# One decoder block on eight cores: the order of the halo and the last head pair at the attention's end, exps released per 256 logits, and the first down weight's split on GpSimd

## The diff under test

Six edits, none of which adds or removes arithmetic:

1. `low_on_vector`: the low part of `d` 0 is made by GpSimd, between that of `uu` 2 and the addition of L1297, and VectorE's `low("d", 0)` is gone.
2. The logits' semaphore counts each instruction of 256 logits where it counted a block of two, and `exps` waits for one at a time.
3. ScalarE does the exponentials of pair 7's first block ahead of the halo's.
4. TensorE transposes pair 7's first block ahead of the halo's probabilities.
5. VectorE's copy of pair 6's second block (`prob_out(PAIRS - 2)`) moves ahead of the halo's copies and of `inverse`.
6. VectorE does both divisions of the pairs 6 and 7 first, and then both low parts.

```diff
 def low_on_vector(u):
-    return (kind == "d" and i < NF - LATE) or (kind in ("o", "g") and i % 2 == 1) or (kind, i) in (("q", 1), ("ug", 0))
+    return (kind == "d" and 0 < i < NF - LATE) or (kind in ("o", "g") and i % 2 == 1) or (kind, i) in (("q", 1), ("ug", 0))
...
             def turn_prob_block(j, b):
-                pe.wait_ge(logits_ok, TB * (j + 1))
+                pe.wait_ge(logits_ok, TB * KV * (j + 1))
...
             turn_prob(PAIRS - 2)
+            turn_prob_block(PAIRS - 1, 0)
             halo_turn_prob()
-            turn_prob_block(PAIRS - 1, 0)
             halo_weigh_v()
...
-            def exps(j):
-                for b in range(TB):
-                    sc.wait_ge(logits_ok, j * TB + b + 1)
+            def exps(j, first=0, end=TB):
+                for b in range(first, end):
                     for h in range(KV):
+                        sc.wait_ge(logits_ok, (j * TB + b) * KV + h + 1)
                         last = sc.activation(prob[j % 2][:, b * KV + h, :], prob[j % 2][:, b * KV + h, :], ACT.Exp, scale=-1.0,
...
             exps(PAIRS - 2)
+            exps(PAIRS - 1, 0, 1)
             halo_exps()
-            exps(PAIRS - 1)
+            exps(PAIRS - 1, 1, TB)
...
                     for h in range(KV):
-                        last = ve.tensor_tensor_reduce(prob[j % 2][:, b * KV + h, :], bank[B_S[j % 2][h]][:, b * 2 * P:(b + 1) * 2 * P],
...
-                    last.then_inc(logits_ok, 1)
+                        ve.tensor_tensor_reduce(prob[j % 2][:, b * KV + h, :], bank[B_S[j % 2][h]][:, b * 2 * P:(b + 1) * 2 * P],
...
+                                                ALU.add, ALU.min, negm[:, j % 2, b, h:h + 1]).then_inc(logits_ok, 1)
...
             sum_sink(PAIRS // 2 - 1)
+            prob_out(PAIRS - 2)
             ve.wait_ge(h_turned, 1)
...
             inverse(PAIRS // 2 - 1)
-            prob_out(PAIRS - 2)
             ve.wait_ge(h_pv, 1)
...
             for i in (PAIRS - 2, PAIRS - 1):
                 divide_o(i)
+            for i in (PAIRS - 2, PAIRS - 1):
                 low_o(i)
             low("o", 1)
...
-                if BEHIND <= f + 1 <= NF - LATE - 1 + BEHIND:
+                if BEHIND < f + 1 <= NF - LATE - 1 + BEHIND:
                     low("d", f + 1 - BEHIND)
```

More of the change, by code:

```diff
@@ L935, in logits @@
                     for h in range(KV):
-                        last = ve.tensor_tensor_reduce(prob[j % 2][:, b * KV + h, :], bank[B_S[j % 2][h]][:, b * 2 * P:(b + 1) * 2 * P],
-                                                       table[:, T_DIST + b * 2 * P:T_DIST + (b + 1) * 2 * P],
-                                                       -SLOPES[h * PAIRS + j], nsink_b[:, h, j:j + 1],
-                                                       ALU.add, ALU.min, negm[:, j % 2, b, h:h + 1])
-                    last.then_inc(logits_ok, 1)
+                        ve.tensor_tensor_reduce(prob[j % 2][:, b * KV + h, :], bank[B_S[j % 2][h]][:, b * 2 * P:(b + 1) * 2 * P],
+                                                table[:, T_DIST + b * 2 * P:T_DIST + (b + 1) * 2 * P],
+                                                -SLOPES[h * PAIRS + j], nsink_b[:, h, j:j + 1],
+                                                ALU.add, ALU.min, negm[:, j % 2, b, h:h + 1]).then_inc(logits_ok, 1)
             def sum_sink(group):
```

## The computation

```python
logits = scores - slopes * dist                       # masked outside the window
m      = max(max(logits), sink)
pexp   = exp(logits - m)
denom  = sum(pexp) + exp(sink - m)
out    = (pexp / denom) @ v ; mix = out @ w_o
x      = layer_norm(ALPHA * x + mix)
ple    = (p @ ple_w) * sigmoid(x @ ple_gate_w + ple_gate_b)
h      = causal_conv3(x @ w_up) + conv_b ; g, u = split(h)
x      = layer_norm(ALPHA * x + (gelu(g) * u) @ w_down + ple)
```

## Baseline

| | |
|---|---|
| median of 3 runs | 322.64 us (322.43 to 322.69) |
| the profiled execution: its own time | 322.54 us |
| its span on the slowest core (core 6) | 320.6 us (all cores: 319.7 to 320.6) |
| TensorE busy | 309.9 us, 97% of the span |
| VectorE, ScalarE, GpSimd busy | 207.2, 181.0, 178.4 us (65, 56, 56%) |
| granted TensorE clock | 0.994 of full speed on core 6, 0.993 to 0.998 over the cores |
| the chain that ended last, by engine | TensorE 81%, VectorE 5%, ScalarE 4%, DMA 4% |

### Its profile

How to read it: one execution, slowest core, us unless ns; L and a number is a source line. 1 busy time by engine, 2 the same in 40 slices (tenths; PEclk the granted TensorE clock), 3 DMA queues, 4 the chain that set the end, 5 groups by cost and what they waited for, 6 DMA issues and landing times.

```text
span 320.6 us, 5886 instructions; the slowest of 8 cores (319.7 to 320.6 us)
## 1 busy us (share of the span) xinstructions
PE 309.9 (97%) x2233; PEld 285.1 (89%) x2233; DVE 207.2 (65%) x393; ACT 181.0 (56%) x329; POOL 178.4 (56%) x97
## 2 busy tenths in 40 slices
PE   8999999999999999999999999999999999999991
PEld 8989999779997888989999999999999999999980
DVE  2686867759966655385656666666666666663564
ACT  4659869777216419875555555555555555555400
POOL 1034762409831626999995566565555556598400
PEclk9999999999999999999999999999999999999997
DMA  7999812407493496439675667677666666654003
GB/s 185 294 341 298 271 45 96 133 3 201 145 271 105 118 272 203 144 129 252 199 216 148 184 180 194 196 198 194 198 180 188 182 176 171 216 146 125 0 18 115
DMA packets 16332, 55.57 MB, mean 173 GB/s; under 512 B 1952, under 2 KB 2096, under 8 KB 16304
## 3 DMA queue, kind: packets, MB, share of 16 engines
q1 hardware_dynamic: 16304, 55.19, 58.8%
HBM read 54.13 MB, written 1.05 MB: 172 GB/s over the span
## 4 chain that ended last, share of the span: by engine, by line
PE 81%; DVE 5%; ACT 4%; DMA 4%; SPq 2%; issue 2%; DVEq 1%; POOL 0%; ACTq 0%; POOLq 0%
PE bank L314 25%; PE bank L315 24%; PE bank L316 24%; DMA table<-tables 4%; PE bank L427 2%; PE bank L406 2%; SPq L283 1%; PE bank L386 1%; DVE w4l L904 1%; PE bank L556 1%; PE bank L520 1%; ACT prob L724 1%; PE bank L441 1%; PE bank L537 1%; ACT front L724 1%
## 5 line engine op out<-in xcount | busy, mean ns | idle before, releaser
L870 ACT ACTIVATE tap<-bank,cols 128x256 f32<-128x256 f32 x44 | 24.8, 565 | 59.6 <-PE bank L316 59.5
L1171 DVE SCALAR_TENSOR_TENSOR tap<-bank,cols,tap 128x256 f32<-128x256 f32 x44 | 21.3, 483 | 52.7 <-ACT tap L870 52.7
L1238 POOL TENSOR_TENSOR w5l<-raw,w5h 128x1024 fp32r<-128x1024 f32 x14 | 35.1, 2510 | 25.4 <-ACT w5h L696 25.4
L1238 POOL TENSOR_TENSOR w2l<-raw,w2h 128x1024 fp32r<-128x1024 f32 x14 | 35.6, 2542 | 24.2 <-ACT w2h L696 24.2
L1238 POOL TENSOR_TENSOR w0l<-raw,w0h 128x1024 fp32r<-128x1024 f32 x13 | 32.2, 2479 | 11.9 <-ACT w0h L696 11.9
L1238 POOL TENSOR_TENSOR w3l<-raw,w3h 128x1024 fp32r<-128x1024 f32 x13 | 33.3, 2561 | 6.1 <-ACT w3h L696 6.1
L904 DVE TENSOR_TENSOR w4l<-raw,w4h 128x1024 fp32r<-128x1024 f32 x11 | 26.6, 2419 | 0.4 <-ACT w4h L696 0.4
L316 PE MATMUL bank<-x1h,w5l 128*128 128x258 f32 x88 | 24.9, 283 | 0.0
L314 PE MATMUL bank<-x1h,w5h 128*128 128x258 f32 x88 | 24.8, 282 | 0.0
L315 PE MATMUL bank<-x1l,w5h 128*128 128x258 f32 x88 | 24.8, 282 | 0.0
L1173 DVE SCALAR_TENSOR_TENSOR bank<-bank,cols,tap 128x256 f32<-128x256 f32 x44 | 21.7, 492 | 3.7 <-issue 0.4
(11 more groups left out here) (351 smaller groups left out, 1058.5 us busy)
## 6 DMA issues: line engine op xcount, KB each, us to landing
raw<-w_up SPq DMA_DIRECT2D x44, 512.0 KB, 5.7
raw<-w_down SPq DMA_DIRECT2D x22, 512.0 KB, 3.5
raw<-w_o SPq DMA_DIRECT2D x8, 512.0 KB, 3.7
raw<-w_gate SPq DMA_DIRECT2D x8, 512.0 KB, 5.5
front<-first_in SPq DMA_DIRECT2D x8, 385.0 KB, 7.9
raw<-w_q SPq DMA_DIRECT2D x6, 512.0 KB, 13.1
raw<-w_ple SPq DMA_DIRECT2D x2, 512.0 KB, 5.1
g_b<-ln_g SPq DMA_DIRECT2D x2, 512.0 KB, 7.4
```

Of the source, the lines that this page charges most:

```text
L870: sc.activation(tap[a][:, :], up_bank(kind, f)[:, HALO:NQ], ACT.Identity, scale=cols[:, c + 2:c + 3], bias=cols[:, c + 3:c + 4]).then_inc( ...
L1171: ve.scalar_tensor_tensor(tap[a][:, :], src[:, 1:1 + TOK], cols[:, c + 1:c + 2], tap[a][:, :], ALU.mult, ALU.add)
L1238: gp.tensor_tensor(w[1][:, :], raw[u % RAW][:, :], f32(w[0][:, :]), ALU.subtract).then_inc(w_lo_gp, 1)
```

## Timing with the edit

The edit hardly moved the run time (-0.41%).

Over 9 executions of each kernel, taken in turn, the changed kernel's median is 321.35 us (320.79 to 322.38), against 322.82 us for the kernel before (322.43 to 337.28). Executions in a slower state, in which the cores of a die run at a clearly lower clock (the one of 337.28 us), are left out of every ratio and count. The ratio is 0.9959, with a 95% interval from 0.9947 to 0.997: it is faster by 0.4%, about 1.3 us. A second series on another chip gave 321.21 us against 322.76, a ratio of 0.9952 [0.9934, 0.9971]. The forecast was 321.0 us, in a range of 320.2 to 321.9.

A forecast was written before the change was run, and what follows sets the result against it. TensorE, busy throughout from 146 us, was taken as the bound, so only its earlier waits counted. Terms of 0.10, 0.55, 0.15 and 0.80 took 1.60 us from 322.54; with 0.1 for the median, 321.0 us, range 320.2 to 321.9.

The forecast's parts named there:

- Terms of 0.10, 0.55, 0.15 and 0.80: Gains in us: halo edits at `turn_rden`, divisions first at `o` 1, pitch of `o` 3 to 5, `d` 0 on GpSimd.
- the third: Units `o` 3 to 5: pitch recovered because GpSimd moves 0.9 us earlier and TensorE only 0.65; gain 0.15 us.
- Two new waits at the halo: TensorE would wait 0.4 us before the halo's transposes and 0.3 us before its product with the values.
- The two paths that end together at `turn_rden`: Halo's transpose path allows `turn_rden` at 66.76, GpSimd's spread about 66.81, against 66.91 before; gain 0.10 us.
- the halo's detour takes more than it gives: Rival at the attention's end: `turn_rden` starts 0.3 us later than before, total 321.4 us; chance 0.17.
- At the end it is worth what edit 3 makes of it: Releasing exponentials per 256 logits: worth nothing in pairs 0 to 5, no separate price at the attention's end.
- what follows edit 6: Behind `o` 1, one pitch's 0.24 us and part of another can come back; gain 0.15 us.
- the restart behind the wait: At `d` 0, the first product after the wait runs some hundredths longer; 0.76 us of wait became 0.80.
- The slack: At `ug` 3, GpSimd's `w5l` would end at 144.3 for a need at 145.1; margin 0.8 us.
- The second division: Rival at `o` 1: the values' product may hold the second division until 69.9; total 321.5 us, chance 0.15.

The follow-up runs named there:

- the swap undone: Changed kernel with the halo's exponentials and transposes put back ahead of pair 7's first block, all else kept: 321.08 us, ratio 0.9941 to the kernel before.
- the scaling moved: Changed kernel with VectorE's scaling of `b1_b` moved from between the residual sums of `o` 1 and `o` 2 to just ahead of `o` 7's: 320.4 us, one execution.
- edit 6 alone: Kernel before with only both divisions of pairs 6 and 7 put ahead of both low parts: 322.83 us, ratio 0.9987 to the kernel before.
- edits 2 to 5 alone: Kernel before with only the logits' release, halo order and VectorE's copy changed: 323.16 us, ratio 0.9999 to the kernel before.
- edit 2 undone: Changed kernel with ScalarE's exponentials waiting again for both logits instructions of a block: 322.65 us, one execution.
- edit 5 undone: Changed kernel with VectorE's copy of pair 6's second block back ahead of the halo's division: 322.12 us, one execution.
- `d` 0 and 1 on GpSimd: Changed kernel with the low part of `d` 1 made by GpSimd as well: 322.49 us, one execution.
- edit 1 alone: Kernel before with only the low part of `d` 0 moved to GpSimd: 322.1 us against 323.13, ratio 0.9972.
- the two kernels with the swap undone: Changed kernel with the old halo order, 321.08 us; and that with `b1_b`'s scaling later and `turn_rden` ahead of the halo's last transpose, 320.48 us.

## Review

### Why the prediction was right, and where it was not

**The sum was right, and three of its four terms lie where they were put.** Terms of 0.10, 0.55, 0.15 and 0.80 stand against 0.10, 0.57, 0.15 and 0.86 measured; the place of the third was another (below). The first exponential of pair 7 was forecast at 62.28 and came at 62.29 (62.90 less 0.61), the halo's transposes at 64.56 and came at 64.50, its product at 65.3 and came at 65.21, `turn_rden` at 66.81 and came at 66.81, `w0l`'s end at 71.85 and came at 71.92. Two new waits at the halo of 0.4 and 0.3 us in the count were 0.2 and 0.4 in the trace. The two paths that end together at `turn_rden`, the halo's and GpSimd's spread, were both foreseen. What made this possible was that the steps were followed on the engine that waits *and* on the one waited for.

**The timed gain is smaller than the work gone,** 1.3 to 1.6 us against 1.68. The metric is the slowest of eight cores, and the first stage's waits (0.6 us more on the slowest core here) are no part of the change. Falls of the clock, told of in the last section, may take a share too: in 5 of the 9 timed executions of the changed kernel, and in 2 of 6 of the second series, some core had a mean clock of 0.990 or less, in none of 38 of the kernel before. That is a count, not a cause shown. The forecast put 0.1 between profile and median and nothing for either; the miss, 0.35 us, is within its range.

**One price was hidden in a sum: edits 3 and 4.** The prediction took the four halo edits together as a gain of 0.10 and asked only where each piece would now lie. It did not ask what edits 2 and 5 would have done without the swap. They would have given 9.05 - 8.59 = 0.46 us; the swap takes 0.36 of it. So the rival "the halo's detour takes more than it gives" was wrong as it was put (`turn_rden` is not later than before) and right in its mechanism.

**Edit 2 got no price of its own,** "At the end it is worth what edit 3 makes of it", as if the new order were the gain. It is the reverse: beside the swap edit 2 is worth 0.40 us (9.35 against 8.95), and without edit 2 the edits 3 to 5 would be a loss of 0.30 (9.35 against 9.05). What edit 2 is worth with the swap undone wasn't measured by itself. Of the 0.46 that it gives together with edit 5, 0.15 lies ahead of the halo's product (7.13 to 6.98) and 0.31 behind it, where edit 5 acts.

**Of what follows edit 6,** the size was right and the place was not. The pitch from `o` 4 to `o` 5 was to come back (0.24 us), and stayed (3.35 to 3.32). What came back was the pitch ahead of it, `o` 3 to `o` 4, from 3.24 to 3.12 us (core 6 before, core 1 after). That the size came out at 0.15 all the same is luck. The reason for the pitch that stayed is in GpSimd's rows: its `w5l` began 0.82 us earlier (78.16 less 0.61 against 78.37), but its next unit `w1l` then waited for ScalarE, and came 0.62 earlier, about as much as TensorE itself. VectorE's `w4l`, behind the scalings, started while `w1l` ran and was held for all of it, and the sum of `o` 3 stands behind `w4l`. The pitch is short where `w4l` ends in time for that sum: on core 3, where it did not meet `w1l`, and with the scaling moved, where it started 2.4 us earlier.

**Edit 1** was under-sized by 0.06: the restart behind the wait cost 0.11 where I had put 0.04. The slack was as forecast: 0.8 us, measured 0.80.

**The second division** was not held up (the two take 0.94 us together): the 0.5 us that stands ahead of the first one is ahead of the first alone. After the change it is there again, 0.47 us between the end of the values' last product of pair 6 (69.10) and 69.57. No run here explains it, and nothing in these experiments was aimed at it; it stays open.

### What to carry to other kernels

When several edits meet at one place, price each against the others left in, not only their sum against the kernel before: here a swap that cost 0.36 us was hidden by its neighbours. An engine that works through a fixed list should ask for its inputs in the order in which they come, and the idle bracket ahead of its first instruction tells when it does not. And if the slowest core's time wanders by half a microsecond, count stages on one core from an anchor just ahead of the change.

### What the hardware showed that was not expected

**The granted clock can fall on one core for a few microseconds in the middle of busy work.** In the kernel with edit 6 alone, the profiled execution, two cores of one die lost time at the attention's end. The windows of core 0, then of core 1 (busy times of TensorE, its loads, VectorE, ScalarE, GpSimd; clock; DMA):

```profile
66.00:68.00 2.00, 1.76 (x15) 0.98 (x13) 1.35 (x5) 1.90 (x6) 0.61 (x1) 1.00 0.00 0
68.00:71.50 3.50, 3.50 (x23) 2.41 (x24) 0.69 (x3) 1.73 (x3) 0.00 (x0) 0.54 0.02 5
71.50:76.00 4.50, 4.50 (x42) 4.33 (x39) 3.23 (x7) 3.62 (x6) 1.34 (x1) 0.98 0.09 15
```

```profile
66.00:68.00 2.00, 1.75 (x15) 1.11 (x13) 1.80 (x6) 1.46 (x4) 0.61 (x1) 1.00 0.00 0
68.00:71.50 3.50, 3.50 (x38) 3.04 (x38) 1.83 (x5) 2.92 (x6) 0.00 (x0) 1.00 0.03 7
```

Core 0 got through 23 products where core 1 got through 38, with a clock near the lower of its two levels (1.2 of 2.4 GHz), after a stretch of 2 us in which both were busy 88% alike. Its span was 322.2 us against 319.8. Of the 14 profiled executions five had such a fall, on 1 to 3 of the 8 cores: edit 6 alone, edits 2 to 5 alone, edit 2 undone, edit 5 undone, and `d` 0 and 1 on GpSimd. Each fall lasted 3.4 us and began 8.8 to 9.9 us behind the halo's first product, near `turn_rden`. It costs the core 1.2 to 1.7 us at `o` 1, of which 0.8 to 1.7 are left at the end. In timed executions, of which the mean clock alone is known, a core at 0.990 or less came in 7 of 15 of the changed kernel and in 6 of 10 of edits 2 to 5 alone, and in none of 38 of the kernel before, 7 of edit 1 alone and 9 and 6 of the two kernels with the swap undone. That mark misses some falls: both cores of edit 6 alone that had one stand at 0.993. And one execution with edits 3 and 4 undone, of 323.45 us, has a core of 321.7 us at 0.992 where the others took 318.3 to 319.1. So in these counts the fall goes with the swap, but it isn't shown that the swap causes it, and since edit 6 alone has no swap, the swap isn't its only condition. Why one core has it and its neighbour with the same instructions has not, no run here tells.

**VectorE's low parts and GpSimd's instructions take turns.** In the changed kernel VectorE's `w1l` started at 145.25 and took 2.25 us: GpSimd's instruction ended at 146.41, and VectorE was done 1.09 later. GpSimd's next, started at 146.37, took 3.38 us where its neighbours take 2.40. The Trainium skill, SBUF — State Buffer, section "Who interferes with whom", says that a VectorE instruction with two inputs in SBUF contends with a GpSimd one that reads it, for a pair of ports that they share and that one of them holds at a time; the trace agrees, on both sides. Each side lost 1.0 us to this overlap: VectorE's instruction takes 1.22 us alone (`w0l` at 71.31). That can be counted in a total. GpSimd has one instruction of 2.4 us more in the changed kernel, and its busy time on the slowest core is 178.4 us as before. Of its instructions of 128x1024, 10 of 66 took more than 2.55 us before and 8 of 67 after.
